# The sample's caches in whole key rows of 2 KB, with one key load through a weight slot

## The chip, the cores and the metric

The kernel runs on one core of a Trainium2 chip. The metric is device time in microseconds of one launch. Each core has five engines with their own instruction streams: TensorE (PE, with its weight loads as PEld), VectorE (DVE), ScalarE (ACT), GpSimd (POOL) and SyncE (SP). Here SyncE issues nearly all plain DMAs, in the order of its program, and GpSimd issues the indirect ones (the gathers).

## The reference

One layer of a streaming encoder, for a prompt of 256 frames and a sample of 8 streams with 16 new frames each, all in float32. The sample attends to caches of 128 past keys per stream. The parts that matter here:

```python
kg, vg = k[sel], v[sel]                                  # branch A: top-k keys by an indexer
logits = einsum('qhd,qkhd->qhk', qx, kg) * scale         # 8 heads of 64
oA = einsum('qhk,qkhd->qhd', softmax(logits), vg)
s = einsum('cqhd,ckhd->chqk', qc, kb) * HEAD_DIM ** -0.5 # branch B: band of chunks, with a bias
oB = einsum('chqk,ckhd->cqhd', softmax(s + bias), vb)
x = x + (sigmoid(gA) * (oA @ w_br_a) + sigmoid(gB) * (oB @ w_br_b)) @ w_out
x = x + PEER(RMSNorm(x))     # 16384 experts; q = h @ w_pq picks 128 of them per token,
                             # dots with rows of u, then a weighted sum of rows of v
```

The inputs cache_a_k, cache_a_v, cache_b_k and cache_b_v have the shape (1, 8 streams, 128 keys, 8 heads, 64): for one stream and key, the 8 heads are 512 values or 2 KB in a row.

## The kernel before

The 384 tokens are three tiles of 128: "first" and "second" (the prompt) and "sample" (8 streams of 16). In the code the lanes are A, B and C. Tile first runs its attention ahead of everything. Then a long loop begins: GpSimd gathers, for each tile, the 128 rows of u that its tokens need (one indirect DMA takes one row of 4 KB for each of 128 tokens, 512 KB), 384 in all, then 128 rows of v for the sample, into a ring of 6 places. VectorE multiplies each row with the tile's h2 (line 1748, the signal row_used lets the next gather go). For the two prompt tiles the sum over rows of v is done on TensorE instead: a dense table of weights (16384 experts by 128 tokens) is built (lines 997 to 1004, 1347, 1735) and multiplied with all of v (line 1362, "dense product"), streamed by SyncE in blocks of 512 KB. The second table is begun after gathered row 256.

Between the rows the other work of tiles second and sample is laid out by hand. The tables SECOND_AT, SAMPLE_AT, QUERY and ROUTE give each step a position: one unit of position is four gathered rows, so VectorE reaches position m after 4m + 2 rows. VectorE, ScalarE and TensorE each run through all positions in order, with the same list of generators at each; only VectorE is paced by rows. TensorE and ScalarE run as far ahead as the semaphores allow, and wait in order. At one position TensorE takes the attention of the sample first, then its gates, then queries of the second tile.

Weights (2 MB each) come through two slots, ring0 (slot 0) and a part of the arena (slot 1), in the order of the list LOADS, which also says which slot. A load waits until the last use of the load that had its slot before (`last_use`). For the second tile these are gate0 to gate3, br_a, br_b, out0, out1 and the four query weights pq0 to pq3; then the same for the sample.

The sample's attention goes by four pairs of heads in each branch (`hp`, 128 columns). For each pair SyncE loads the keys of all streams, 128 keys by 8 streams by 128 columns, into one of the two places of `raw` (`cache_load("k", n)`, n from 0 to 7), and the values into `vc` or, for the last two, into `raw`. The source of such a load is runs of 512 bytes. TensorE transposes a pair's keys (line 1148, by the helper at line 1034), ScalarE copies them to kcT (line 744), and TensorE scores the pair (lines 1155 and 1162, signal sample_pair_scored). The queries for the scores are laid apart by streams in `qm`, which has two places: on VectorE

```python
v.wait_ge(to(C, "pair_scored"), m - 1)
signal(streams_apart(qm[:, m % 2, :], C.qT[br][:, hp, :]), "qm_ready")
```

copies pair m of 0 to 7 one position ahead of its score (line 1415 is the helper's). Then VectorE takes the softmax of a branch (lines 1561 or 1574, 1578, then 1583 two positions later), and TensorE transposes the probabilities and multiplies with the values (lines 1200 and 1206, signal sample_pv_done). Query n of the second tile is two halves of two runs of 16 matmuls (line 1310) and a score matmul (line 1319).

Of the kernel before, what the change touches and what calls it, by code (L numbers as in the profile page):

```python
# [15 lines left out]
P = 128  # L16
# [91 lines left out]
SAMPLE_AT = dict(index_heads=5.5, heads_a=12, index=16.5, select=21, score_a=[21.5, 22.5, 23.5, 24], soft_a=26,  # L108
                 values_a=[27.5, 28, 28.5, 29.5], heads_b=26.5, score_b=[29.5, 31, 32.5, 33.5], soft_b=36.5,
                 values_b=[39, 39.5, 40.5, 41], gates=[34, 35, 38, 41], gate_copy=[37.5, 37.5, 38.5, 41.5],  # L110
                 branch=[44.5, 46.5], merge=48, out=[49.5, 51.5], scale=53.5, h2=55)
# [3 lines left out]
FIRST = -9  # L115
QUERY = dict(first=[-8, -4, -3, -2], second=[25, 27, 29, 31], sample=[55.5, 57.5, 59, 61])

# [35 lines left out]
def build(nc, i, o):  # L153

    with ExitStack() as ctx:
# [81 lines left out]
        tmp_late = part(0, 2048)  # L237
        raw = part(0, 2048).rearrange("p (s b c) -> p s b c", s=2, b=STREAMS)
        kT = [chunks(part(2048 + 1024 * n, 1024), PAIRS) for n in range(2)]
        kcT = part(2048, 2048).rearrange("p (s b c) -> p s b c", s=2, b=STREAMS)  # L240
        hT_first = chunks(part(4096, 1024), DC)
        v_first = [part(5120 + 512 * n, 512) for n in range(2)]
        cikT = part(4096, 1024).rearrange("p (b c) -> p b c", b=STREAMS)

        vc = part(4096, 2048).rearrange("p (s b c) -> p s b c", s=2, b=STREAMS)
        hT_second = chunks(part(6144, 1024), DC)
# [129 lines left out]
        LOADS += [("late", name, n % 2) for n, name in enumerate(NAMES7)]  # L376
        LOADS += [(owner, name, (n + 1) % 2) for owner in ("second", "sample") for n, name in enumerate(REST)]

# [3 lines left out]
        def last_use(n):  # L382

            owner, name, _ = LOADS[n]
            if name in NAMES7:
                return f"{owner}_group_done", (NAMES7.index(name) + 1) * (2 if owner == "late" else 1)
            if name[:2] == "br":
                return f"{owner}_branches_done", "ab".index(name[3]) + 1
            k = int(name[-1]) + 1
            return {"gate": (f"{owner}_gate_done", k), "out": (f"{owner}_out_done", k),  # L390
                    "pq": (f"{owner}_query_done", QG * k)}[name[:-1]]

        def weights_dram(name):
            for group_name, c0, c in GROUPS:
                if name == group_name:
                    return i["w_in"][:, c0:c0 + c].rearrange("(k p) c -> p k c", p=P)
# [61 lines left out]
        def _(sp):  # L458
# [53 lines left out]

            def cache_load(what, n):

                br, hp = divmod(n, PAIRS)
                src = i[f"cache_{'ab'[br]}_{what}"][0].rearrange("b k h d -> k b (h d)")[:, :, hp * P:hp * P + P]
                if n >= 2:

                    b2, hp2 = divmod(n - 2, PAIRS)
                    if what == "k":  # L520
                        sp.wait_ge(to(C, "transposed"), batch(C, "cache", b2, hp2, 1) + 1)
                    elif n < 6:
                        sp.wait_ge(to(C, "pv_done"), b2 * PAIRS + hp2 + 1)
                    else:
                        sp.wait_ge(to(C, "transposed"), batch(C, "cache", 1, hp, 1) + 1)
                dst = raw if what == "k" or n >= 6 else vc
                sp.dma_start(dst[:, n % 2], src).then_inc(S(f"{what}cache_in{n % 2}"), 16)

# [26 lines left out]
            for name in ("gate2", "gate3", "br_a"):  # L555
                weights("second", name)
            sp.wait_ge(to(GL, "heads_ready"), 4)
            cache_load("k", 0)
            cache_load("k", 1)
            weights("second", "br_b")  # L560

            sp.wait_ge(to(B, "logits_read"), 2)
            load_bias(bias[:, 1], P, 127, "sample_bias_in")
            for name in ("out0", "out1"):
                weights("second", name)

            sp.wait_ge(to(B, "pv_done"), 2 * PAIRS)
            sp.wait_ge(to(C, "index_done"), 1)
            cache_load("v", 0)
            cache_load("v", 1)  # L570
            cache_load("k", 2)
            cache_load("k", 3)
            weights("second", "pq0")
            weights("second", "pq1")
            cache_load("k", 4)
            cache_load("k", 5)
            weights("second", "pq2")
            cache_load("v", 2)
# [12 lines left out]

# [137 lines left out]
        def _(act):  # L729
# [71 lines left out]
            def steps(L):  # L801
# [23 lines left out]
                for br in range(2):  # L825
                    ab = "ab"[br]
                    if L is C:
                        for hp in range(PAIRS):
                            yield at["score_" + ab][hp]
                            n = br * PAIRS + hp  # L830
                            if n == 0:
                                act.wait_ge(to(B, "logits_done"), 2)
                            for half in range(2):
# [106 lines left out]
            def dense_weights(t):  # L940
# [10 lines left out]
                def put(g):  # L951
# [7 lines left out]
                    elif t == 0 and first == 4 * TOKENS:  # L959
                        act.wait_ge(to(C, "pair_scored"), 2 * PAIRS)  # L960
                    elif t == 0 and first == 12 * TOKENS:
                        act.wait_ge(to(C, "logits_read"), 2)
                    elif t == 0 and first == 0:
                        act.wait_ge(to(C, "pv_done"), 2 * PAIRS)
                    elif t == 0 and first == 22 * TOKENS:
# [57 lines left out]
        def _(pe):  # L1023
# [110 lines left out]
            def scores(L, br):  # L1134
# [7 lines left out]
                for hp in range(PAIRS):  # L1142
                    n = br * PAIRS + hp
                    if L is C:
                        yield AT["sample"]["score_" + "ab"[br]][hp]
                        pe.wait_ge(S(f"kcache_in{n % 2}"), 16 * (n // 2 + 1))
                        for half in range(2):
                            transposes(C, ("cache", br, hp, half), [raw[:, n % 2, b]
                                                                    for b in range(4 * half, 4 * half + 4)])
                        pe.wait_ge(to(C, "transposes_copied"), batch(C, "cache", br, hp, 1) + 1)  # L1150
                        pe.wait_ge(S("qm_ready"), n + 1)
# [17 lines left out]
            def values(L, br):  # L1169
# [9 lines left out]
                for hp in range(PAIRS):  # L1179
# [6 lines left out]
                    n = br * PAIRS + hp  # L1186
                    cached = vc if n < 6 else raw
# [14 lines left out]
                    for b in range(STREAMS if L is C else 0):  # L1202
                        for odd in range(2):
                            out = bank[HD * odd:HD * odd + HD, hp * P + b * NEW:hp * P + b * NEW + NEW]
                            p0 = odd * 2 * P + b * NEW
                            ins = pe.matmul(out, cached[:, n % 2, b, HD * odd:HD * odd + HD], probT[:, hp % 2, p0:p0 + NEW],
                                            start=False, stop=b == STREAMS - 1, skip_group_check=True)
# [600 lines left out]
```

## Time and profile before

| what | value |
|---|---|
| median of three runs | 1311.64 us (1308.47 to 1312.94) |
| profiled execution | 1311.09 us, its span 1309.3 us |
| TensorE busy | 1086.3 us, 83% of the span |
| VectorE busy | 952.7 us, 73% |
| GpSimd busy | 665.7 us, 51% |
| ScalarE busy | 318.5 us, 24% |
| bytes moved by DMA | 460.63 MB, mean 352 GB/s |
| chain that ended last | DMA 39%, PE 25%, DVE 17%, ACT 8%, POOL 4% |

Busy times are those of instructions that the hardware profiler recorded in one execution; the DMA figures are of the core's 16 DMA engines. The shares are means over stages with quite different limits, so the stages have to be read one by one.

### The profile page before, as it was taken

What the parts mean: (1) busy time and instruction counts of PE and PEld (TensorE: products, weight loads), DVE (VectorE), ACT (ScalarE), POOL (GpSimd) and SP (SyncE); (2) the same over time, 40 slices, a digit from 0 to 9 for tenths busy, and PEclk for the clock granted to TensorE, in tenths of its full rate; (3) what the DMA queues carried; (4) which work ended last, traced back from release to release, by engine and by line L of the source; (5) the groups of instructions that cost most, each with busy time, mean ns of one, the idle gap of its engine ahead of it and who ended that gap; (6) DMA issues with size and microseconds to landing.
All of it is one profiled execution on the core that took longest, in us unless ns stands there. A gap on an engine that the chain in (4) does not pass through costs nothing.

```text
span 1309.3 us, 12979 instructions
## 1 busy us (share of the span) xinstructions
PE 1086.3 (83%) x4321; PEld 725.8 (55%) x4321; DVE 952.7 (73%) x2063; ACT 318.5 (24%) x844; POOL 665.7 (51%) x570
## 2 busy tenths in 40 slices
PE   6899999897768668564787737799999999999997
PEld 3344673443334567332456736666666666666665
DVE  3621288987699798996887999988966566666666
ACT  1332123232411212031556539920000000000000
POOL 2200058357465665566687565567644554444442
PEclk9999998998979879686887977789999999999999
DMA  9986589859999999999999987789999999999998
GB/s 334 359 304 228 208 307 363 335 204 381 354 372 340 393 331 382 375 382 349 369 375 328 367 314 248 231 309 405 401 410 410 409 410 409 410 409 409 409 409 332
DMA packets 167348, 460.63 MB, mean 352 GB/s; under 512 B 14913, under 2 KB 36849, under 8 KB 167025
## 3 DMA queue, kind: packets, MB, share of 16 engines
q0 software_dynamic: 74784, 271.66, 54.7%
q1 hardware_dynamic: 92496, 188.14, 38.8%
q8 instruction: 34, 0.56, 0.2%
q14 instruction: 34, 0.27, 0.1%
HBM read 453.41 MB, written 6.34 MB: 351 GB/s over the span
## 4 chain that ended last, share of the span: by engine, by line
DMA 39%; PE 25%; DVE 17%; ACT 8%; POOL 4%; SPq 4%; issue 3%; DVEq 0%; ACTq 0%; POOLq 0%
DMA rows_ring<-in_peer_v,expert 16%; DMA rows_ring<-in_peer_u,expert 13%; DVE rows_ring L1748 7%; PE accumA L1062 5%; POOL rows_ring L711 4%; PE accumB L1062 3%; DMA ring<-in_w_in 3%; ACT hot L997 3%; DVE x L1753 2%; PE accumB L1083 2%; PE wide L1310 2%; DMA arena<-in_cache_b_k 2%; PE wide L1222 2%; DMA arena<-in_w_out 2%; ACT arena L744 2%
## 5 line engine op out<-in xcount | busy, mean ns | idle before, releaser
L711 POOL DMA_INDIRECT rows_ring<-in_peer_u,expert x384 | 497.3, 1295 | 335.6 <-DVE dots L1748 240.6
L1748 DVE CUSTOM_DVE_ANT_0 rows_ring<-rows_ring,arena 128x1024 f32<-128x1024 f32 x384 | 459.6, 1224 | 119.3 <-DMA rows_ring<-in_peer_u,expert 116.5
L1362 PE MATMUL wide<-ring,arena 128*128 128x512 f32 x1024 | 441.9, 594 | 0.7 <-issue 0.7
L1362 PEld LDWEIGHTS wide<-ring,arena 128*128 128x128 f32 x1024 | 302.4, 296 | 139.8 <-issue 4.0
L1753 DVE SCALAR_TENSOR_TENSOR x<-rows_ring,dots,x 128x1024 f32<-128x1024 f32 x128 | 164.4, 1285 | 94.3 <-DMA rows_ring<-in_peer_v,expert 93.7
L711 POOL DMA_INDIRECT rows_ring<-in_peer_v,expert x128 | 125.7, 982 | 136.9 <-DVE x L1753 126.5
L1034 PE MATMUL transB<-ident,arena 128*128 128x128 f32 x165 | 31.1, 315 | 45.5 <-ACT arena L744 17.0
L744 ACT ACTIVATE arena<-transB 128x512 f32<-128x512 f32 (+2 forms) x44 | 24.7, 564 | 126.6 <-PE transB L1034 126.6
L1034 PEld LDWEIGHTS transB<-ident,arena 128*128 128x128 f32 x165 | 21.2, 159 | 53.7 <-ACT arena L744 19.6
L1347 PE MATMUL accumA<-arena,hot 128*128 128x128 f32 x128 | 23.0, 337 | 28.6 <-ACT arena L1000 18.4
L1062 PE MATMUL accumA<-ring,arena 128*128 128x512 f32 (+1 forms) x96 | 41.7, 593 | 5.2 <-DMA ring<-in_w_in 3.2
L626 POOL TENSOR_SCALAR ssx<-ssx 128x1 f32<-128x1 f32 x6 | 1.3, 212 | 87.6 <-ACT rows_ring L732 78.8
L1062 PE MATMUL accumA<-arena 128*128 128x512 f32 x80 | 40.8, 670 | 5.4 <-ACT accumA L782 2.7
L1310 PE MATMUL wide<-arena 128*128 128x128 f32 x320 | 41.0, 293 | 0.8 <-ACT arena L744 0.8
L1000 ACT ACTIVATE arena<-arena,turned 128x128 f32<-128x128 bf16 x128 | 41.7, 399 | 0.0
L1310 PEld LDWEIGHTS wide<-arena 128*128 128x128 f32 x320 | 40.6, 210 | 1.0 <-issue 1.0
L997 ACT ACTIVATE hot<-iota,turned 128x128 f32<-128x128 f32 x128 | 40.6, 392 | 0.0
L1347 PEld LDWEIGHTS accumA<-arena,hot 128*128 128x128 f32 x128 | 20.5, 242 | 32.2 <-issue 32.2
L1735 DVE TENSOR_SCALAR gain<-iota,turned 128x128 f32<-128x128 f32 x128 | 35.7, 364 | 3.4 <-PE accumA L1347 3.4
L1347 PE MATMUL transA<-gain,hot 128*128 128x128 f32 x128 | 27.7, 384 | 12.0 <-ACT hot L1004 11.8
L1347 PE MATMUL transA<-arena,hot 128*128 128x128 f32 x128 | 20.5, 310 | 19.1 <-issue 15.2
L1347 PE MATMUL accumA<-gain,hot 128*128 128x128 f32 x128 | 25.2, 358 | 12.7 <-ACT hot L1004 12.7
(297 smaller groups left out, 1410.1 us busy)
## 6 DMA issues: line engine op xcount, KB each, us to landing
ring<-in_peer_v SPq DMA_DIRECT2D x128, 512.0 KB, 6.8
arena<-in_w_in SPq DMA_DIRECT2D x15, 2048.0 KB, 15.7
ring<-in_w_in SPq DMA_DIRECT2D x9, 2048.0 KB
arena<-in_w_pq SPq DMA_DIRECT2D x7, 2048.0 KB, 17.4
ring<-in_w_pq SPq DMA_DIRECT2D x5, 2048.0 KB
arena<-in_w_out SPq DMA_DIRECT2D x4, 2048.0 KB, 14.3
arena<-in_w_br_a SPq DMA_DIRECT2D x3, 2048.0 KB, 13.2
ring<-in_w_br_b SPq DMA_DIRECT2D x3, 2048.0 KB
```

Of the source, the lines that this page charges most:

```text
L711: pool.indirect_dma_start(rowbuf[:, n % ROWS, :], None, u_rows if n < U_ROWS else v_rows, index).then_inc(S(f"rows{n % ROWS}"), 16)
L744: ins = act.activation(dst, src, ACT.Copy)
L997: act.activation(hot2[:, n % 2, j * P:j * P + P], iota[:, :], ACT.Abs, bias=turned[:, 1, tok:tok + 1]).then_inc(S("apart"), 1)
L1000: ins = act.activation(hot1[0][:, g % 2, j * P:j * P + P], both[:, g % 2, 0, :, j], ACT.Copy, scale=turned[:, 2, tok:tok + 1])
L1034: ins = pe.transpose(L.trans[n % count][:, m * P:m * P + P], src, ident[:, :])
L1062: ins = pe.matmul(accum[u % 2][:, 0:GROUPS[g][2]], L.hT[:, c, :], slot_weights(G.name, name)[:, c, :], start=c == 0, stop=c == DC - 1)
L1310: ins = pe.matmul(L.query_banks[k % 2][:, 0:P], slot_weights(L.name, f"pq{q}")[:, c, k * P:k * P + P], L.h2T[:, c, :], start=c == 0, stop= ...
L1347: ins = pe.matmul(built[(g + 1) % 2][:, j * P:j * P + P], hot2[:, n % 2, j * P:j * P + P], hot1[t][:, n % 2, j * P:j * P + P], start=True, ...
L1362: return pe.matmul(wide[:, 2 * t + half, :], dense[t][:, :, b], vblock[:, b % VBLOCKS, half * 512:half * 512 + 512], start=b == 0, stop=b ...
L1735: ins = v.tensor_scalar(hot1[t][:, n % 2, j * P:j * P + P], iota[:, :], turned[:, 0, tok:tok + 1], turned[:, 2, tok:tok + 1], ALU.is_equal ...
L1748: v.tensor_tensor_reduce(row, row, h2[:, t, :], 1.0, 0.0, ALU.mult, ALU.add, dots[:, t, k:k + 1]).then_inc(S("row_used"), 1)
L1753: v.scalar_tensor_tensor(out=x1[:, SAMPLE, :], in0=row, scalar=dots[:, SAMPLE, k:k + 1], in1=x1[:, SAMPLE, :], op0=ALU.mult, op1=ALU.add). ...
```

## The change

The four heads' pairs of a cache are no longer loaded apart. A load now takes whole key rows of 2 KB. Branch B's keys become one load of 2 MB, listed in LOADS as ("sample", "keys_b") for slot 0, after query weight pq1; query weight pq3 of the second tile moves from slot 0 to slot 1. Branch A's keys, branch A's values and branch B's values go one after the other through one place of 4096 values, `cached`, in four loads of two streams each. kcT moves to where `raw` was. The order of SyncE's program, some waits of ScalarE, and positions of the sample's branch B scores, softmax, values and gates, and of the second tile's query 3, change with it.

```diff
-                 values_a=[27.5, 28, 28.5, 29.5], heads_b=26.5, score_b=[29.5, 31, 32.5, 33.5], soft_b=36.5,
-                 values_b=[39, 39.5, 40.5, 41], gates=[34, 35, 38, 41], gate_copy=[37.5, 37.5, 38.5, 41.5],
+                 values_a=[27.5, 28, 28.5, 29.5], heads_b=26.5, score_b=[31.5, 32.5, 33.5, 34.5], soft_b=37,
+                 values_b=[39.5, 40, 40.5, 41], gates=[35, 36.5, 38.5, 41], gate_copy=[38, 38, 39, 41.5],
-QUERY = dict(first=[-8, -4, -3, -2], second=[25, 27, 29, 31], sample=[55.5, 57.5, 59, 61])
+QUERY = dict(first=[-8, -4, -3, -2], second=[25, 27, 29, 32], sample=[55.5, 57.5, 59, 61])
...
-        raw = part(0, 2048).rearrange("p (s b c) -> p s b c", s=2, b=STREAMS)
-        kcT = part(2048, 2048).rearrange("p (s b c) -> p s b c", s=2, b=STREAMS)
+        kcT = part(0, 2048).rearrange("p (s b c) -> p s b c", s=2, b=STREAMS)
-        vc = part(4096, 2048).rearrange("p (s b c) -> p s b c", s=2, b=STREAMS)
+        cached = part(2048, 4096).rearrange("p (b c) -> p b c", b=STREAMS)
...
-        LOADS += [(owner, name, (n + 1) % 2) for owner in ("second", "sample") for n, name in enumerate(REST)]
+        LOADS += [("second", name, (n + 1) % 2) for n, name in enumerate(REST[:-1])] + [("second", REST[-1], 1)]
+        LOADS += [("sample", "keys_b", 0)] + [("sample", name, (n + 1) % 2) for n, name in enumerate(REST)]
...
+            if name == "keys_b":
+                return "sample_transposed", batch(C, "cache", 1, PAIRS - 1, 1) + 1
...
+            def cache_load(n, pairs=range(PAIRS)):
+                src = i["cache_" + ("a_k", "a_v", "b_v")[n]][0].rearrange("b k h d -> k b (h d)")
+                for m in pairs:
+                    if n == 0:
+                        sp.wait_ge(*[(to(B, "logits_done"), 2), (to(B, "logits_done"), 2), (to(C, "index_done"), 1),
+                                     (to(B, "pv_done"), 2 * PAIRS)][m])
+                    elif n == 1:
+                        sp.wait_ge(to(C, "transposed"), batch(C, "cache", 0, PAIRS - 1, 1) + 1)
+                    else:
+                        sp.wait_ge(to(C, "pv_done"), PAIRS)
+                    sp.dma_start(cached[:, 2 * m:2 * m + 2, :], src[:, 2 * m:2 * m + 2, :]).then_inc(S("cache_in"), 16)
...
-            sp.wait_ge(to(GL, "heads_ready"), 4)
-            cache_load("k", 0)
-            cache_load("k", 1)
+            cache_load(0, [0, 1])
             weights("second", "br_b")
             sp.wait_ge(to(B, "logits_read"), 2)
             load_bias(bias[:, 1], P, 127, "sample_bias_in")
-            for name in ("out0", "out1"):
-                weights("second", name)
-            sp.wait_ge(to(B, "pv_done"), 2 * PAIRS)
-            sp.wait_ge(to(C, "index_done"), 1)
-            cache_load("v", 0)
-            cache_load("v", 1)
-            cache_load("k", 2)
-            cache_load("k", 3)
+            cache_load(0, [3])
+            weights("second", "out0")
+            weights("second", "out1")
+            cache_load(0, [2])
             weights("second", "pq0")
             weights("second", "pq1")
-            cache_load("k", 4)
-            cache_load("k", 5)
+            cache_load(1)
             weights("second", "pq2")
-            cache_load("v", 2)
-            cache_load("v", 3)
+            weights("sample", "keys_b")
+            cache_load(2)
             weights("second", "pq3")
-            cache_load("v", 4)
-            cache_load("v", 5)
-            cache_load("k", 6)
-            weights("sample", "gate0")
-            cache_load("k", 7)
-            for name in ("gate1", "gate2", "gate3"):
+            for name in ("gate0", "gate1", "gate2", "gate3"):
                 weights("sample", name)
-                if name == "gate1":
-                    cache_load("v", 6)
-                    cache_load("v", 7)
...
-                        act.wait_ge(to(C, "pair_scored"), 2 * PAIRS)     # ScalarE, a group of the dense table
+                        act.wait_ge(to(C, "pv_done"), 2 * PAIRS)
...
-                        pe.wait_ge(S(f"kcache_in{n % 2}"), 16 * (n // 2 + 1))
+                        if br:
+                            weights_wait(pe, "sample", "keys_b")
+                        else:
+                            pe.wait_ge(S("cache_in"), 64)
+                        stored = slot_weights("sample", "keys_b") if br else cached
...
-                        pe.wait_ge(S(f"vcache_in{n % 2}"), 16 * (n // 2 + 1))
+                        pe.wait_ge(S("cache_in"), 64 * (br + 2))
```

## Rows read from the trace of the kernel before

**Rows 1.** The page's first line.

```profile
span 1309.3 us, 12979 instructions
```

**Rows 2.** Busy by stage: stretch, its length, engines' busy us, clock, DMA share, GB/s.

```profile
340.00:600.00 260.00, 181.93 (x1324) 127.86 (x1323) 228.27 (x596) 58.15 (x129) 156.83 (x114) 0.83 0.99 363
600.00:777.00 177.00, 115.72 (x630) 89.88 (x628) 148.77 (x329) 87.27 (x223) 116.71 (x90) 0.81 0.96 353
777.00:860.00 83.00, 53.83 (x259) 45.85 (x259) 79.30 (x215) 75.31 (x198) 50.61 (x39) 0.71 0.76 245
860.00:1303.00 443.00, 441.93 (x1024) 302.43 (x1024) 297.03 (x440) 6.67 (x10) 224.24 (x213) 1.00 1.01 402
20.00:60.00 40.00, 34.45 (x115) 15.50 (x113) 28.12 (x76) 8.38 (x15) 9.34 (x12) 1.00 1.04 397
...
486.00:522.00 36.00, 31.00 (x336) 28.74 (x332) 32.11 (x101) 8.96 (x20) 21.18 (x17) 0.95 1.04 365
```

**Rows 3.** VectorE's waits, 340 to 600 us: total us, times, longest.

```profile
DVE rows_ring L1748 <- DMA rows_ring<-in_peer_u,expert: 22.4, 20, 3.6
DVE arena L1597 <- PE transA L1222: 2.8, 1, 2.8
DVE arena L1574 <- PE wide L1162: 1.2, 1, 1.2
```

**Rows 4.** The page's DMA issues: count, KB each, median us to landing.

```profile
arena<-in_cache_a_k SPq DMA_DIRECT2D x4, 512.0 KB, 16.6
```

**Rows 5.** SyncE's DMA issues in order of time: start, length of the issue.

```profile
394.05 0.37 SPq L467 DMA_DIRECT2D ring<-in_w_out  x1
...
486.78 0.58 SPq L467 DMA_DIRECT2D ring<-in_w_pq  x1
...
508.67 3.45 SPq L467 DMA_DIRECT2D arena<-in_w_in  x1
512.16 5.47 SPq L527 DMA_DIRECT2D arena<-in_cache_b_k  x1
```

**Rows 6.** TensorE's instructions in order of time: start, us; idle before, with its releaser.

```profile
441.54 3.78 PE L1310 MATMUL accumA<-arena 128*128 128x128 f32 x16 [4.43 <-DMA arena<-in_w_pq]
445.12 3.12 PE L1310 MATMUL transA<-arena 128*128 128x128 f32 x16
...
474.49 1.11 PE L1034 MATMUL transB<-ident,arena 128*128 128x128 f32 x4 [8.01 <-DVE arena L1583]
...
481.92 1.95 PE L1310 MATMUL transA<-arena,ring 128*128 128x128 f32 x16
...
495.03 1.06 PE L1206 MATMUL accumB<-arena 128*64 128x16 f32 x32
...
507.75 0.60 PE L1034 MATMUL transB<-ident,arena 128*128 128x128 f32 x4
...
510.85 1.95 PE L1162 MATMUL wide<-arena 64*128 64x128 f32 x32
512.73 2.05 PE L1310 MATMUL accumA<-arena,ring 128*128 128x128 f32 x16
...
541.14 1.11 PE L1034 MATMUL transB<-ident,arena 128*128 128x128 f32 x4 [11.74 <-DMA arena<-in_cache_b_k]
```

**Rows 7.** VectorE's instructions in order of time.

```profile
450.66 2.29 DVE L1561 SCALAR_TENSOR_TENSOR arena<-wide,arena 128x2048 f32<-128x2048 f32 x1
472.14 2.29 DVE L1583 TENSOR_TENSOR arena<-arena,rowinv 128x2048 f32<-128x2048 f32 x1
...
514.78 0.23 DVE L1415 COPY arena<-arena 128x128 f32<-128x128 f32 x1
...
521.85 0.19 DVE L1685 SCALAR_TENSOR_TENSOR expert<-keys 128x32 uint32<-128x32 f32 x1
...
549.06 2.48 DVE L1574 SCALAR_TENSOR_TENSOR arena<-wide,arena 128x1024 f32<-128x1024 f32 x2 [1.23 <-PE wide L1162]
```

**Rows 8.** The loads of w_pq, 2 MB each: time to landing, least, median, most.

```profile
DMA to landing us min/median/max: 7.9/17.4/25.7
```

More of the change, by code:

```diff
@@ L393, in weights_dram @@
         def weights_dram(name):
+            if name == "keys_b":
+                return i["cache_b_k"][0].rearrange("b k h d -> k b (h d)")
             for group_name, c0, c in GROUPS:
@@ L511, in load_tables @@
                 load_bias(new_bias[:, :, :], NEW, 255, "new_bias_in")
[L513 to L523, printed above, removed]
-                    else:
-                        sp.wait_ge(to(C, "transposed"), batch(C, "cache", 1, hp, 1) + 1)
-                dst = raw if what == "k" or n >= 6 else vc
-                sp.dma_start(dst[:, n % 2], src).then_inc(S(f"{what}cache_in{n % 2}"), 16)
+            def cache_load(n, pairs=range(PAIRS)):
[6 more added lines that the diff above has]
+                        sp.wait_ge(to(C, "transposed"), batch(C, "cache", 0, PAIRS - 1, 1) + 1)
+                    else:
+                        sp.wait_ge(to(C, "pv_done"), PAIRS)
+                    sp.dma_start(cached[:, 2 * m:2 * m + 2, :], src[:, 2 * m:2 * m + 2, :]).then_inc(S("cache_in"), 16)
             for name in ("bq", "bk"):
@@ L831, in steps @@
                             if n == 0:
-                                act.wait_ge(to(B, "logits_done"), 2)
+                                act.wait_ge(to(GL, "heads_ready"), 4)
                             for half in range(2):
@@ L959, in put @@
                     elif t == 0 and first == 4 * TOKENS:
-                        act.wait_ge(to(C, "pair_scored"), 2 * PAIRS)
+                        act.wait_ge(to(C, "pv_done"), 2 * PAIRS)
                     elif t == 0 and first == 12 * TOKENS:
                         act.wait_ge(to(C, "logits_read"), 2)
-                    elif t == 0 and first == 0:
-                        act.wait_ge(to(C, "pv_done"), 2 * PAIRS)
                     elif t == 0 and first == 22 * TOKENS:
@@ L1145, in scores @@
                         yield AT["sample"]["score_" + "ab"[br]][hp]
-                        pe.wait_ge(S(f"kcache_in{n % 2}"), 16 * (n // 2 + 1))
+                        if br:
[3 more added lines that the diff above has]
+                        stored = slot_weights("sample", "keys_b") if br else cached
                         for half in range(2):
-                            transposes(C, ("cache", br, hp, half), [raw[:, n % 2, b]
+                            transposes(C, ("cache", br, hp, half), [stored[:, b, hp * P:hp * P + P]
                                                                     for b in range(4 * half, 4 * half + 4)])
@@ L1186, in values @@
                     n = br * PAIRS + hp
-                    cached = vc if n < 6 else raw
                     if L is C:
-                        pe.wait_ge(S(f"vcache_in{n % 2}"), 16 * (n // 2 + 1))
+                        pe.wait_ge(S("cache_in"), 64 * (br + 2))
                     for odd in range(2):
@@ L1205, in values @@
                             p0 = odd * 2 * P + b * NEW
-                            ins = pe.matmul(out, cached[:, n % 2, b, HD * odd:HD * odd + HD], probT[:, hp % 2, p0:p0 + NEW],
+                            ins = pe.matmul(out, cached[:, b, hp * P + HD * odd:hp * P + HD * odd + HD],
+                                            probT[:, hp % 2, p0:p0 + NEW],
                                             start=False, stop=b == STREAMS - 1, skip_group_check=True)
```

## The prediction

> **What bounds the kernel now.** I read the busy times by stage first [rows 2]. From 860 us on TensorE is busy 441.9 of 443 us on the dense product of the expert values, and the DMA engines are full (share 1.01, 402 GB/s). That stage cannot shrink by this change, and it starts when the second table of dense weights is put, which itself starts after gathered row 256. So what counts is how soon VectorE gets through the first 256 gathered rows: every microsecond won or lost on VectorE between 340 and 777 us should shift the end by as much. Between 340 and 600 us, where all cache loads lie, VectorE is busy 228.3 of 260 us and the DMA engines are full as well (0.99). Its own idle time is then the thing to explain, and the waits of VectorE in that stretch [rows 3] explain most of it: 22.4 us for gathered rows that had not landed, 2.8 us for a branch product, and only 1.2 us for anything made of cached keys (line 1574, the softmax of branch B). TensorE did wait 11.7 us for the last key load [rows 6], and the chain that ended last passes through that load, but what stood behind it on VectorE was 1.2 us. So the visible stall is almost worthless; the change must earn its time in the gathered rows.
>
> **What is removed and its price.** Sixteen loads of 512 KB in runs of 512 bytes [rows 4] become thirteen of the same 8 MB in runs of 2 KB. TensorE, ScalarE and VectorE do the same work on the same shapes. What the shorter runs cost is not shown alone, so I bound it. From below: the stretch with cache loads moved 363 GB/s at a share of 0.99, the one without 353 at 0.96 [rows 2], that is 367 and 368 GB/s per full share, so nothing. From above: the weight-only stretch (20 to 60 us, all 2 KB runs) moved 397 at 1.04, or 382 per share. 363 GB/s times 260 us is 94.4 MB, which is 257 us at 367 and 247 us at 382: 10 us of DMA time. Only the 22.4 us of row waits can turn that into VectorE time. I take the middle, 5 us, because the row waits sit in stretches where the engines are full, yet weights alone keep them full there too. Bounds 0 and 10; 22.4 if every row wait went.
>
> The Trainium skill, page "DMA: Bandwidth & Descriptors", Specifications, sets the smallest transfer at full rate at 512 bytes. By that rule the old runs were at full rate already, the 5 us would be 0 and the sum would be 1323 us. The equal 367 and 368 agree with it; the 382 speaks against it.
>
> The 1.2 us at line 1574 goes, since all keys of branch B now come in one load well ahead of position 37.
>
> **What is added: a later query weight.** This is the step that decides. Query load pq3 used to go to slot 0 as soon as query 1 had been multiplied: issued at 486.78, long before its use at 512.73 [rows 5, 6]. Now keys_b takes slot 0 at that moment and pq3 goes to slot 1, behind pq2, so it waits until query 2 is done. It also stands in SyncE's program behind the four value loads of branch B, which wait for the fourth pair of branch A's values. In times of the trace before: query 1 is done at 483.9 (481.92 + 1.95), so keys_b (2 MB) goes out at 484. The fourth pair of values ends at 496.1, so the branch B values (2 MB) go out at 496. Query 2's second half no longer has scores ahead of it (they move from 29.5 to 31.5) and so runs at 496 to 500 (two runs of 1.95), and pq3 (2 MB) goes out at 500.5.
>
> How fast do these 6 MB land? From 486 to 522 us the engines moved 365 GB/s, 13.1 MB, of which 17 gathered rows of 512 KB (POOL's 17 instructions) are 8.9 MB [rows 2]; 4.2 MB or 117 GB/s was left for SyncE's queue. If the bigger runs lift the total to the 400 of the last stage, 152 GB/s is left, and 2.1 MB takes 13.8 us. keys_b lands at 498, the values at 512, pq3 at about 525.
>
> **What stands behind it.** On TensorE the first half of query 3 (position 32) is in order ahead of the second pair of branch B scores (32.5); before, pair two came first (both at 31). So that pair waits for pq3. After an idle stretch the first query half took 3.8 + 3.1 us instead of 1.95 + 1.95 [rows 6], so 525 becomes 532. A pair costs 5 us (507.75 to 512.8), so pair two is scored at 537. On VectorE, the copy of the query for pair four at line 1415 waits for just that signal (sample_pair_scored 6), because the two buffers of qm are used in turn. It stood at position 32.5 and ran at 514.78, 2 us after the signal; now it is at 33.5, right after the routing step that ends at 522.0 [rows 7]. VectorE would therefore stop from 522 to 537: 15 us, and all gathered rows stop with it. While it stops, the row ring fills and the gathers leave the DMA engines to pq3, so I take 13. Bounds: with the fastest landing of such a load, 7.9 us [rows 8], pq3 is there at 508.5, the pair is scored at about 518 and the stop is 0; with two loads at the 17.4 us median behind each other from 496, it is 531, 543 and 21 us.
>
> **Edits that I cost at nothing.** Branch A's keys stand earlier in SyncE's program. The last of them, streams 4 and 5, go out behind out1, which went out at 394.05 [rows 5]: 2.6 MB at 152 GB/s is there at about 411, and four pairs of 5 us with out1's product between them end before 450.66, when VectorE asks for them [rows 7]. Branch A's values go out when the last key is transposed, some 20 us ahead of 450.66, and the first of them is multiplied after the transposes at 474.49 [rows 6]. The sample's gate 0 gets its slot 1 only when query 3 is done, at about 541 instead of the 508.67 of before, and lands near 555; TensorE was held until 541.14 by the old key load and had a pair to score after it [rows 5, 6], so gate 0 and what follows starts some 6 to 9 us later than before. What covers it is that VectorE asks for nothing from the gates before position 46; without that cover up to 9 us would be lost there. ScalarE's changed waits ask for earlier signals, or for ones that belong to position 41 when asked at 46.
>
> **Sum.** 1311.1 us (the profiled execution; span 1309.3 [rows 1]) + 13 for the stop at line 1415 - 1.2 for line 1574 - 5 of row waits = 1317.9, say 1318. The median of the three runs before is 1311.6, half a microsecond above the profiled one. Something like 0.3%, 4 us, is what a measurement of this kernel can tell from no change.
>
> **The rivals.**
> Pq3 comes in time, and the change does what it says. For it: SyncE's queue shares the engines with nothing else once the gathers stop, and the fastest landing is 7.9 us. Against it: two other 2 MB loads are ahead. 1311.1 - 1.2 - 5 = 1305, faster. It decides once pq3 lands before about 511.
> The DMA engines are the true bound of 340 to 600: all 22.4 us of row waits go, in spite of the stop. For it: the share of 0.99. 1311.1 + 13 - 1.2 - 22.4 = 1300.5.
> The longer runs bring nothing to the gathers (the 367 and 368): 1311.1 + 13 - 1.2 = 1323. The rule of the skill named above would have it so.
> The stop is small, some 5 us, and cancels against the gain: 1310, no change.
>
> **How the numbers follow.** Forecast 0.50, own range 1313 to 1326 (a stop of 8 to 21), in which 0.12 lies below 1315.6; pq3 in time 0.20; DMA bound 0.07; nothing for the gathers 0.13; cancelling 0.10. Faster: 0.20 + 0.07 = 0.27. Same: 0.10 + 0.12 = 0.22. Slower: 0.38 + 0.13 = 0.51. The range goes from 1303, a little under the rival in time, to 1326, the stop of 21 us with the gain; it leaves out the DMA-bound case and some tails.
>
> **What would show it.** A wait of VectorE of some 13 us at line 1415 for TensorE's score matmul of line 1162, about 45 to 50 us after branch A's softmax ends at line 1583; before it a wait of TensorE at line 1310 for in_w_pq; pq3 issued after the branch B values and landing some 25 us later; no wait for the cache loads at line 1034; row waits between 340 and 600 down to some 17 us. The dense product would start some 7 us later than 860 and take the same 442 us. If line 1415 shows no wait, the forecast is wrong and the time is near 1305; if the wait is there but the dense product starts no later, the rows have given it back.

## The result, and the profile after

The changed kernel takes 1319.99 us (median of 20 runs), the kernel before 1308.70 us on the same chips (20 runs): a ratio of 1.0075, 95% interval 1.0052 to 1.0097. It is slower, by some 10 us. The two medians alone lie 11.3 us apart; the ratio leaves out one run of the changed kernel that fell in a slow state. The profiled executions say the same: a span of 1318.3 us against 1309.3 [rows 1].

VectorE's waits come first, since the prediction put all the change there. The columns are those of [rows 3]: the wait and its releaser, total us, times, longest; the stretch is 340 to 600 us again.

```profile
DVE arena L1402 <- PE wide L1149: 21.9, 2, 19.8
DVE rows_ring L1735 <- DMA rows_ring<-in_peer_u,expert: 16.9, 14, 4.0
DVE arena L1584 <- PE transA L1209: 2.4, 1, 2.4
```

Line 1402 of the new file is the old 1415, the copy of a pair's query (the file is 13 lines shorter there); 1149 is the old 1162, 1735 the old 1748, 1584 the old 1597. The wait named in the prediction stands at the head, larger than it said, and the 1.2 us of the softmax (old line 1574) are gone. The row waits are down from 22.4 to 16.9 us, but this stretch holds fewer rows than before, so like must be set beside like below.

SyncE's issues, in order of time (start, length of the issue), answer to [rows 5]:

```profile
484.85 0.37 SPq L471 DMA_DIRECT2D ring<-in_cache_b_k  x1
...
497.08 1.91 SPq L528 DMA_DIRECT2D arena<-in_cache_b_v  x4
501.77 0.37 SPq L471 DMA_DIRECT2D arena<-in_w_pq  x1
544.15 0.37 SPq L471 DMA_DIRECT2D arena<-in_w_in  x1
```

TensorE's instructions around it (start, us; idle before with its releaser) answer to [rows 6]; line 1297 is the query product, 1017 the key transposes, 1149 the scores of a pair:

```profile
499.79 1.95 PE L1297 MATMUL transA<-arena 128*128 128x128 f32 x16
...
506.20 1.95 PE L1149 MATMUL wide<-arena 64*128 64x128 f32 x32
...
529.11 3.78 PE L1297 MATMUL accumA<-arena 128*128 128x128 f32 x16 [20.95 <-DMA arena<-in_w_pq]
532.68 2.93 PE L1297 MATMUL transA<-arena 128*128 128x128 f32 x16
535.45 0.60 PE L1017 MATMUL transB<-ident,ring 128*128 128x128 f32 x4
...
538.40 1.95 PE L1149 MATMUL wide<-arena 64*128 64x128 f32 x32
```

And VectorE, where the routing step ends at 520.7 and the next instruction, the query copy of pair four, begins 19.8 us later [rows 7]:

```profile
520.48 0.19 DVE L1672 SCALAR_TENSOR_TENSOR expert<-keys 128x32 uint32<-128x32 f32 x1
540.47 0.23 DVE L1402 COPY arena<-arena 128x128 f32<-128x128 f32 x1 [19.80 <-PE wide L1149]
```

The reader is to see one thread through three engines: pq3 goes out at 501.77 behind the values, lands at 529.1; TensorE stands still for 20.95 us at the first half of query 3; pair two is behind it in TensorE's order; VectorE's copy waits for pair two.

Busy time by stretch (columns as in [rows 2]) shows what the DMA engines did meanwhile:

```profile
502.00:521.00 19.00, 4.53 (x52) 3.87 (x52) 18.12 (x61) 5.02 (x8) 11.51 (x10) 0.73 1.04 399
521.00:530.00 9.00, 0.90 (x4) 0.90 (x5) 0.00 (x0) 0.00 (x0) 0.68 (x1) 0.50 0.66 259
530.00:541.00 11.00, 9.62 (x80) 9.03 (x80) 0.53 (x2) 1.53 (x4) 0.00 (x0) 0.79 0.00 0
```

Once VectorE stops, GpSimd issues no new gather: 259 GB/s until pq3 is there, then nothing for 11 us. TensorE, idle since 508, is granted 0.50 of its clock (1.2 of 2.4 GHz) from 521 to 530, and the first half of query 3 takes 3.78 + 2.93 us instead of the 2.05 + 1.95 us of before.

Where the time stays and where it is given back can be read from the time at which VectorE is done with gathered row n, that is the end of the n-th instruction of line 1748 (before) or 1735 (after), us:

| row | 64 | 120 | 136 | 144 | 160 | 176 | 200 | 256 | 296 |
|---|---|---|---|---|---|---|---|---|---|
| before | 352.4 | 485.6 | 520.6 | 538.2 | 580.0 | 611.1 | 659.7 | 776.8 | 862.2 |
| after | 350.6 | 485.6 | 519.3 | 555.5 | 593.5 | 621.9 | 670.0 | 787.5 | 872.8 |
| difference | -1.8 | 0.0 | -1.4 | +17.3 | +13.5 | +10.9 | +10.3 | +10.7 | +10.6 |

The stop adds 18.7 us between rows 136 and 144, and by row 176 the difference is 6.4 us smaller: rows 144 to 176 take 66.4 us after, 72.8 before. That is not shown to be the stop giving back. Two kernels below that have no stop take nearly as little there, 67.4 us (positions alone) and 67.7 (query 3 late). Like set beside like, from 340 us to row 176 (at 611 before, at 622 after), the row waits are

```profile
DVE rows_ring L1748 <- DMA rows_ring<-in_peer_u,expert: 27.8, 24, 3.6
```

before and

```profile
DVE rows_ring L1735 <- DMA rows_ring<-in_peer_u,expert: 19.6, 18, 4.0
```

after; from row 64 on they are 23.8 and 15.6 us, 8.2 less. The account from row 64 to 176 in these two executions: 21.9 at line 1402, less 8.2 of row waits, less 1.2 at the softmax, less 0.4 at line 1584: 12.1 us. The rows say 12.7 (from -1.8 to +10.9). The dense product then starts at 870.47 instead of 860.2, 10.3 us later, and with 1.3 us less from there to the end the span's 9.0 is left. Other executions are done with row 64 up to 5 us earlier and 7 us later than the kernel before, so the single microseconds of this account belong to these two.

### The profile page after: what moved, and what is told of

Its sections match the earlier page's. It is cut to its first block, busy times and chain, and to the rows that moved or that the text cites. A ratio compares the mean times of both kernels' runs of the same rounds, so it can differ in the third digit from the quotient of the medians.

```text
span 1318.3 us, 12975 instructions
## 1 busy us (share of the span) xinstructions
PE 1084.8 (82%) x4321; PEld 725.6 (55%) x4321; DVE 953.1 (72%) x2063; ACT 318.7 (24%) x844; POOL 667.2 (51%) x570
## 4 chain that ended last, share of the span: by engine, by line
DMA 37%; PE 22%; DVE 21%; POOL 8%; ACT 7%; issue 4%; SPq 1%; DVEq 0%; ACTq 0%; POOLq 0%
DMA rows_ring<-in_peer_v,expert 16%; DMA rows_ring<-in_peer_u,expert 12%; DVE rows_ring L1735 9%; POOL rows_ring L696 8%; PE accumA L1045 4%; DMA ring<-in_w_in 3%; PE accumB L1045 3%; ACT hot L980 2%; DVE x L1740 2%; PE wide L1297 2%; DMA arena<-in_w_pq 2%; PE accumB L1066 2%; ACT hot L987 1%; ACT arena L729 1%; DMA bias_rows<-arena 1%
## 5 line engine op out<-in xcount | busy, mean ns | idle before, releaser
L1017 PE MATMUL transB<-ident,arena 128*128 128x128 f32 x133 | 25.1, 315 | 35.8 <-ACT arena L729 17.6
L1017 PEld LDWEIGHTS transB<-ident,arena 128*128 128x128 f32 x133 | 17.0, 158 | 42.8 <-ACT arena L729 19.0
L1334 PE MATMUL accumA<-gain,hot 128*128 128x128 f32 x128 | 28.2, 389 | 14.4 <-ACT hot L987 14.4
L1045 PEld LDWEIGHTS accumA<-ring,arena 128*128 128x128 f32 x96 | 20.4, 218 | 26.6 <-issue 17.8
## 6 DMA issues: line engine op xcount, KB each, us to landing
ring<-in_peer_v SPq DMA_DIRECT2D x128, 512.0 KB, 6.7
arena<-in_w_pq SPq DMA_DIRECT2D x8, 2048.0 KB, 11.6
```

The source lines that it names most:

```text
L1017: ins = pe.transpose(L.trans[n % count][:, m * P:m * P + P], src, ident[:, :])
L1045: ins = pe.matmul(accum[u % 2][:, 0:GROUPS[g][2]], L.hT[:, c, :], slot_weights(G.name, name)[:, c, :], start=c == 0, stop=c == DC - 1)
L1334: ins = pe.matmul(built[(g + 1) % 2][:, j * P:j * P + P], hot2[:, n % 2, j * P:j * P + P], hot1[t][:, n % 2, j * P:j * P + P], start=True, ...
```

## The experiments

All ratios are to the kernel before, run on the same chip, with 95% intervals. A single run of one of these kernels scatters by some 0.7% either way, so differences of a few microseconds rest on medians, and the waits are read from one profiled execution each.

### The order on TensorE alone: query 3 behind the pair

```
-QUERY = dict(..., second=[25, 27, 29, 32], ...)
+QUERY = dict(..., second=[25, 27, 29, 33.5], ...)
```

> The changed kernel with one number other: the second tile's query 3 stands at position 33.5 instead of 32, so that on TensorE three pairs of branch B scores come ahead of it; loads, slots and order of SyncE as changed. Theory (VectorE stops because pair two is scored behind a query whose weight lands late): the 19.8 us wait at line 1402 falls below 2 us, TensorE still waits for the query weight but nothing of VectorE stands behind it, and the time goes to 1302 to 1308 us, below the kernel before. Rival (the loads themselves, 2 KB runs and their new order in SyncE's queue, hold the gathers up): the time stays at 1316 or more.

1309.80 us, ratio 0.9989 (0.9963 to 1.0016). VectorE's waits, 340 to 620 us, then TensorE's first use of pq3:

```profile
DVE rows_ring L1735 <- DMA rows_ring<-in_peer_u,expert: 27.3, 21, 5.2
DVE arena L1584 <- PE transA L1209: 1.9, 1, 1.9
```

```profile
530.72 2.49 PE L1297 MATMUL accumA<-arena 128*128 128x128 f32 x16 [3.18 <-DMA arena<-in_w_pq]
```

pq3 is there no sooner (530.7), yet line 1402 waits for nothing and the loss is gone. So the lateness of pq3 costs only through what stands behind it. And with the stop gone, the rest of the change is worth little: 1.5 us by the medians, the interval of the ratio on both sides of 1. The 1302 to 1308 expected was too low: no gain is left to see.

This kernel also shows what a stop is worth, as it differs from the changed one in a single number. VectorE waits 21.9 us at line 1402 there and not at all here. The times are 0.86% apart (1.0075 and 0.9989), some 11 us, and the profiled spans 13.1 us (1318.3 and 1305.2). Over rows 64 to 176 alone the two executions are 20.5 us apart (271.4 and 250.9), but the changed kernel was done with row 64 5.8 us sooner. Six executions without the long stop (before, and five of these experiments) are done with row 64 between 347.9 and 358.9 us, but with row 176 between 606.0 and 611.8: most of a lead at row 64 is lost without any stop. That the stop is paid only in part because it falls on such a lead is argued from these few executions, not shown.

### The load in time: pq3 ahead of branch B's values

```
+            weights("second", "pq3")
             cache_load(2)
-            weights("second", "pq3")
```

> The changed kernel with one order other: query weight pq3 is issued ahead of the four value loads of branch B instead of behind them. Theory (each 2 MB in front costs about 13 us of landing): pq3 lands some 12 us sooner, near 516 instead of 529, the wait at line 1402 shrinks from 19.8 to some 7 us, and the time to about 1310. Rival (the late issue of pq3 alone, and the gathers beside it, set its landing): the wait stays at 15 us or more and the time at 1318.

1307.18 us, ratio 0.9982 (0.9955 to 1.0009). The time is a little under the 1310 expected. With 2 MB fewer in front, pq3 lands 14.5 us sooner:

```profile
514.63 3.78 PE L1297 MATMUL accumA<-arena 128*128 128x128 f32 x16 [7.12 <-DMA arena<-in_w_pq]
```

VectorE's waits, 340 to 620 us:

```profile
DVE rows_ring L1735 <- DMA rows_ring<-in_peer_u,expert: 24.0, 19, 4.1
DVE arena L1402 <- PE wide L1149: 7.7, 2, 4.3
DVE x L1598 <- PE transA L1272: 3.9, 1, 3.9
```

The wait of 19.8 becomes 4.3, less than the 7 expected; the other 3.4 at line 1402, and line 1598, belong to branch A's keys around 425 us. From the other side, this shows the same cause.

### The positions alone, on the kernel before

```
-    score_b=[29.5, 31, 32.5, 33.5], soft_b=36.5, values_b=[39, 39.5, 40.5, 41], gates=[34, 35, 38, 41], ...
+    score_b=[31.5, 32.5, 33.5, 34.5], soft_b=37, values_b=[39.5, 40, 40.5, 41], gates=[35, 36.5, 38.5, 41], ...
-    QUERY ... second=[25, 27, 29, 31]
+    QUERY ... second=[25, 27, 29, 32]
```

> The kernel before with only the positions of the change (scores of branch B, softmax, values, gates, query 3 at 32): loads, slots and runs as before. Theory (the order on TensorE costs nothing when the query weight is there early): no wait of VectorE above 3 us at the copy of line 1415, and the time within 4 us of the kernel before, 1305 to 1313. Rival (the positions cost the time by themselves): 1317 or more.

1309.17 us, ratio 0.9989 (0.9962 to 1.0016). No wait at the query copy, although query 3 stands before pair two here as well: its weight is in time (it lands at 511.6 us and is used at 512.0). VectorE's waits, 340 to 620 us:

```profile
DVE rows_ring L1748 <- DMA rows_ring<-in_peer_u,expert: 29.2, 25, 4.5
DVE arena L1597 <- PE transA L1222: 2.8, 1, 2.8
```

The new order by itself costs nothing that can be measured. From row 64 to 176 the row waits are 19.7 us here, against 23.8 before, with the same loads.

### The late slot alone, with the old loads

To the kernel above, pq3 goes to slot 1; the caches keep their 16 loads in runs of 512 bytes.

```
-LOADS += [(owner, name, (n + 1) % 2) for owner in ("second", "sample") for n, name in enumerate(REST)]
+LOADS += [("second", name, (n + 1) % 2) for n, name in enumerate(REST[:-1])] + [("second", REST[-1], 1)]
+LOADS += [("sample", name, (n + 1) % 2) for n, name in enumerate(REST)]
```

> The kernel before with the positions of the change and one thing more: query weight pq3 goes to slot 1, as in the change; every cache load is as before, in runs of 512 bytes by pairs. Theory (the late query weight ahead of pair two is enough): TensorE waits 10 us or more for in_w_pq ahead of query 3, VectorE waits 8 to 20 us at line 1415, and the time is 1316 to 1326. Rival (it takes the whole key rows of the change): no such wait, and 1305 to 1313 as with the positions alone.

1314.09 us, ratio 1.0020 (1.0001 to 1.0040). VectorE's waits from row 64 to row 176 (357.7 to 620.8 us):

```profile
DVE rows_ring L1749 <- DMA rows_ring<-in_peer_u,expert: 16.0, 14, 3.2
DVE arena L1416 <- PE wide L1163: 9.4, 1, 9.4
DVE arena L1575 <- PE wide L1163: 3.7, 1, 3.7
```

TensorE's first half of query 3 in this kernel (line 1311):

```profile
524.32 3.60 PE L1311 MATMUL accumA<-arena 128*128 128x128 f32 x16 [9.76 <-DMA arena<-in_w_pq]
```

The stop is there without the new loads (line 1416 is the query copy). The 3.7 us come by another way: gate 0 waits for the same slot and goes out at 538.25 instead of the 512.30 of the positions alone, and branch B's last keys stand behind it in SyncE's program.

The time is below the 1316 to 1326 expected, a miss in size, and why stays open. The profiled execution was the slowest of the twelve (1320.64) and lies 13.8 us above the profiled one of the positions alone (1306.82). Over the same rows, 64 to 176, it takes 9.4 us longer (263.2 and 253.8): 13.1 us of new waits (9.4 + 3.7) less 3.7 us of row waits (19.7 to 16.0). The medians are 4.9 us apart (1314.09 and 1309.17), and how long VectorE waits in a median execution was not profiled. That the late slot makes the wait is shown; what the wait costs by itself is not.

### Both cures, and branch A's keys ahead

First the two cures together (query 3 at 33.5, its load ahead of the values).

> The changed kernel with both repairs: query 3 at 33.5, and pq3 issued ahead of branch B's values. Theory: no wait of VectorE for branch B scores; if the remaining waits for scored pairs of branch A (0 to 7 us, they differ from one execution to another) stay, the time is 1303 to 1308 us. Rival (the gathers pace the stretch by themselves, so that a repaired wait comes back as a wait for rows): the same as either repair alone, 1307 to 1310.

1308.36 us, ratio 0.9961 (0.9939 to 0.9983): faster than before by more than the interval. But the interval overlaps those of either cure alone, so that the two together bring more than one is not shown. Then, in addition, branch A's last keys go out ahead of the out product's second weight, because line 1402 still had 2 to 3 us near 430 us in some executions, for pairs whose keys came late:

```
+            cache_load(0, [2])
             weights("second", "out1")
-            cache_load(0, [2])
```

> As the kernel with both repairs, and the last quarter of branch A's keys is issued ahead of out1 instead of behind it. Theory (the wait for branch A's second pair, and of out1's product behind the first, comes from that load landing at 408 to 412): TensorE no longer waits for in_cache_a_k, VectorE's waits at lines 1402 and 1598 near 425 us vanish (2 to 7 us in the runs so far), the time falls by 1 to 4 us below the kernel with both repairs. Rival (they are covered by row waits that follow): no difference.

1302.56 us, ratio 0.9933 (0.9908 to 0.9958), the fastest version here: 0.67% under the kernel before, where the changed kernel is 0.75% above it. Its interval overlaps that of the two cures, so what this last step brings by itself is not settled. Its profiled execution was its slowest (1314.65), so it is read for its waits alone, VectorE's, 340 to 620 us:

```profile
DVE rows_ring L1735 <- DMA rows_ring<-in_peer_u,expert: 27.3, 21, 4.1
DVE arena L1561 <- PE transA L1017: 6.4, 1, 6.4
DVE arena L1584 <- PE transA L1209: 2.3, 1, 2.3
```

Line 1402 waits no more, neither near 430 nor at 540, though it did not in the execution with query 3 late either. The 6.4 us end at 340.41, at the edge of the stretch, in the second tile's softmax of branch B; the kernel before has 6.1 us at the same place (333.88), so they are no part of the change.

### What the length of the runs is worth

First attempt: in the kernel with query 3 late, each cache load is cut in four by pairs of heads, which makes runs of 512 bytes.

```
-sp.dma_start(cached[:, 2*m:2*m+2, :], src[:, 2*m:2*m+2, :])
+for hp in range(PAIRS):
+    part4 = slice(hp * P, hp * P + P)
+    sp.dma_start(cached[:, 2*m:2*m+2, part4], src[:, 2*m:2*m+2, part4])
```

> The kernel with query 3 at 33.5, but every cache load in runs of 512 bytes again (each load cut in four by head pairs; same bytes, same places, same order). Theory (long runs relieve the gathers by some 5 us): 4 to 6 us slower than the same kernel with 2 KB runs, row waits between 340 and 600 us up by as much. Rival (512 byte runs move at the full rate): within 2 us of it. If they cost 10 us, the upper bound of the prediction holds.

1321.36 us, ratio 1.0089 (1.0056 to 1.0122): 11.6 us above query 3 late, more than the 4 to 6 expected. But this has four times as many loads too. The control was meant to be as many loads in runs of 2 KB, cut by 32 partitions:

```
+    part4 = slice(hp * 32, hp * 32 + 32)
+    sp.dma_start(cached[part4, 2*m:2*m+2, :], src[part4, 2*m:2*m+2, :])
```

> The control of the kernel with short runs: query 3 at 33.5, and each cache load cut in four as there, but by rows of keys (32 partitions each), so that the runs stay 2 KB and the number of loads is the same as with short runs. Theory (the length of the runs made the short-run kernel 11 us slower): within 3 us of the kernel with query 3 at 33.5, 1307 to 1312. Rival (the number of loads made it slower): 1318 or more.

1340.80 us, ratio 1.0222 (1.0191 to 1.0252), a miss for every theory. The stretch 340 to 600 us:

```profile
340.00:600.00 260.00, 158.32 (x1119) 114.05 (x1119) 201.44 (x527) 46.98 (x108) 132.09 (x104) 0.77 0.95 316
```

The same stretch with whole loads (query 3 late):

```profile
340.00:600.00 260.00, 178.71 (x1324) 123.32 (x1323) 229.81 (x596) 58.24 (x129) 151.74 (x115) 0.85 0.98 372
```

333 GB/s per full share (316 at 0.95) stand against 380 (372 at 0.98). With as many loads as in the first attempt, and longer runs, this kernel is 19 us slower than that one, so loads over 32 partitions cost something by themselves, and this is no control. The Trainium skill, page "SBUF — State Buffer", section "Door 1: The DMA port swizzle", has 32 partitions in a row reach half of the 16 ports; the lower rate is in accord with that, but no run here takes it apart further.

The clean pair: 32 loads of one stream each, 256 KB over all 128 partitions, in both. In the one the place keeps a key's row together, in the other it is laid out by pairs of heads, so that the same load falls into runs of 512 bytes.

```
 for b in (2*m, 2*m+1):
     sp.dma_start(cached[:, b], src[:, b].rearrange("k (s c) -> k s c", s=PAIRS))
...
-cached = part(2048, 4096).rearrange("p (b s c) -> p b s c", ...)          # runs of 2 KB
+cached = part(2048, 4096).rearrange("p (m s b c) -> p m b s c", m=4, ...) # runs of 512 bytes
```

> A pair with the next kernel. Query 3 at 33.5; every cache load is one stream of 128 key rows (256 KB, 32 loads), runs of 2 KB on both sides. Theory: the number of loads at full height of 128 partitions costs little, so the time is that of the kernel with query 3 at 33.5, 1307 to 1312. Rival (more loads are slower by themselves): 1316 or more.

> The same 32 loads of one stream, in the same order, but the rows are laid out by head pairs in the core's memory, so each load moves in runs of 512 bytes; the computation reads the same values from there. Theory (run length): 4 to 12 us slower than the kernel with the same loads in 2 KB runs. Rival (512 byte runs move at the full rate): within 2 us of it.

Long 1309.52 us, ratio 0.9983 (0.9953 to 1.0012); short 1324.80 us, ratio 1.0114 (1.0078 to 1.0150). The same bytes in the same 32 loads cost 15.3 us more in short runs, above the 4 to 12 expected. SyncE's issues with long runs:

```profile
484.83 4.20 SPq L475 DMA_DIRECT2D ring<-in_cache_b_k  x8
497.06 3.66 SPq L535 DMA_DIRECT2D arena<-in_cache_b_v  x8
501.75 0.38 SPq L477 DMA_DIRECT2D arena<-in_w_pq  x1
```

and with short ones:

```profile
494.92 9.43 SPq L475 DMA_DIRECT2D ring<-in_cache_b_k  x8
507.14 16.67 SPq L535 DMA_DIRECT2D arena<-in_cache_b_v  x8
523.86 3.34 SPq L477 DMA_DIRECT2D arena<-in_w_pq  x1
```

The stretch 340 to 600 us, long first:

```profile
340.00:600.00 260.00, 180.26 (x1316) 123.72 (x1317) 226.31 (x592) 58.18 (x129) 153.53 (x115) 0.82 0.98 366
```

```profile
340.00:600.00 260.00, 163.81 (x1145) 115.05 (x1145) 215.91 (x572) 52.09 (x120) 144.17 (x109) 0.81 0.96 342
```

Per full share that is 373 against 356 GB/s; and the short loads hold SyncE itself, 16.67 us for eight issues instead of 3.66. pq3 goes out 22 us later; 10 us of that are there at keys_b already (494.92 and 484.83), the rest comes with these eight issues. VectorE pays at several places (columns as above, short runs, from row 64 to row 176, 350.5 to 621.8 us):

```profile
DVE rows_ring L1743 <- DMA rows_ring<-in_peer_u,expert: 20.0, 15, 4.1
DVE arena L1410 <- PE wide L1157: 8.7, 3, 4.5
DVE x L1606 <- PE transA L1280: 4.5, 1, 4.5
DVE rowinv L1577 <- ACT arena L837: 2.9, 1, 2.9
```

Over the same rows the execution with long runs has 16.1 us of row waits, 3.4 at line 1410, 2.2 at line 1606 and none at line 1577. VectorE is 8.2 us behind it by row 104 (455.5 and 447.3), where branch A's last keys land at 417.7 instead of 409.9, and 15.8 us by row 176 (621.8 and 606.0). So half of the loss is there by branch A's scores, and half comes after; how it divides between the slower engines and the held queue was not taken apart. The rule quoted in the prediction, that 512 bytes is enough for the full rate, does not carry here: the measurement decides. The section "Why small descriptors are slow (HBM only)" of the same page of the Trainium skill, "DMA: Bandwidth & Descriptors", speaks of three cycles on top of each packet's one per 32 bytes; by that, as an estimate, 19/16 against 67/64, 13% more for 8.4 MB that take 22.5 us at 373 GB/s, some 3 us. The sign is right; the 15.3 us is more.

## Why the prediction came out as it did, step by step

**The mechanism** held: the later slot, the order on TensorE, the two buffers of the query in turn, and VectorE standing behind them. Each link was broken by itself (order, time of the load) or made by itself (the slot, on top of the positions), and the wait went or came.

**The issue times** came within 1.3 us: keys_b 484.85 (484 said), values 497.08 (496), pq3 501.77 (500.5).

**The landing was too early: 525 said, 529.1 measured.** The 6.3 MB of keys_b, values and pq3 took 44.2 us from 484.85, or 142 GB/s, not 152: the 399 GB/s that I had assumed throughout came only after 502 (373 from 484.85 to 502). At 27.3 us from issue to landing this load took longer than any of before [rows 8]. The 152 itself was near by luck. I had taken each of POOL's 17 instructions for a row moved between 486 and 522 us, which left 117 GB/s. The DMA queues of the kernel before in that stretch (packets, MB, share; q0 holds the gathers, q1 SyncE's loads) say otherwise:

```profile
q0 software_dynamic: 2156, 7.83, 57.9%
q1 hardware_dynamic: 5727, 5.27, 45.2%
```

SyncE's queue already had 146 GB/s with short runs. The lift by longer runs that was to make 152 out of 117 is not there.

**The stop was mis-sized: 13 said, 19.8 at that place, and 21.9 with the 2.1 at 427 us.** 4.1 us are the landing, 1.3 VectorE's earlier arrival (520.7 for 522), and 2 had been taken off because the gathers were to leave the DMA engines to pq3. They did not: VectorE stopped only 8.4 us before pq3 landed, the engines moved less in that time (259 GB/s), and most of it was gathers already issued. The queues from 521 to 530 us:

```profile
q0 software_dynamic: 516, 1.85, 51.9%
q1 hardware_dynamic: 252, 0.48, 14.2%
```

From the landing to the copy it took 11.4 us for 12. 13 + 4.1 + 1.3 + 2 - 0.6 = 19.8. The upper bound of 21 held for the one wait and was passed by the sum.

**Branch A's keys were not free.** I had them at 411 and VectorE asking at 450.66; but the query copy asks earlier, and TensorE waited for the keys, which the prediction's signs had excluded (old line 1034, now 1017):

```profile
408.56 0.63 PE L1017 MATMUL transB<-ident,arena 128*128 128x128 f32 x4 [1.45 <-DMA arena<-in_cache_a_k]
```

```profile
427.07 0.23 DVE L1402 COPY arena<-arena 128x128 f32<-128x128 f32 x1 [2.08 <-PE wide L1149]
```

It is the same double buffer as at 540. I looked for the consumer of the whole (the softmax) and not for that of each pair. The size varies between executions: with query 3 late the same copy waits for nothing, with its load first for 3.4 us.

**The row waits: -5 said, -8.2 measured** over the same rows, but the reason given, the longer runs, is not borne out. From row 64 to 176 they are 23.8 us before, 19.7 with the positions alone, 17.5 with query 3 late and 15.6 in the changed kernel. Read from one execution each, 4.1 us go with the positions, old loads and all, a term the prediction did not have; 2.2 go with the loads and 1.9 with the stop. The 2.2 are not clear of the scatter: other executions with long runs and no long stop have 16.1 (32 loads) and 19.2 us (keys ahead). And by the medians positions alone and query 3 late are equal (0.9989 both).

**What the two errors did.** +6.8 was the sum of the terms, +12.1 measured; 1.8 us gained before row 64 and 1.3 from the dense product on bring the span's difference to +9.0. The predicted 1317.9 is a time and stands beside 1320.06 of the profiled execution and the median of 1319.99. That they are 2 us apart is in part luck: a stop 8.9 us longer than said, offset by row waits that fell further, mostly for other reasons than the one given, and by the two smaller amounts.

**The rivals.** Pq3 in time (1305) did not happen, and when it is made to happen the time is 1307 to 1310, since the longer runs bring little in this order. That longer runs bring nothing at all is wrong as a property of the loads (15 us in the clean pair) but nearly right against the kernel before; the time of 1320.0 lies between the forecast's 1317.9 and this rival's 1323 and does not part them. The kernel before already read in short runs, and the long ones in 32 loads gain nothing on it that can be measured (0.9983, interval across 1). A likely reason, argued and not shown, is that it loads pair by pair in the order of need, so that a slow load holds up one pair, where whole rows need every load before the first pair. My bounds of 0 to 10 us of DMA time left out the loads that follow in SyncE's queue. That the engines are the true bound (1300.5) is ruled out: through 11 us of the stop they moved nothing. The small stop that cancels (1310) did not come, though the kernel with the late slot alone is near to it.

**The gates** cost nothing that shows, as said: gate 0 goes out at 544.15 instead of 508.67, and from row 176 to row 296 the lag stays between 10.3 and 10.9 us.

## What to carry to other kernels

When a load moves to a place that comes free later, find its first consumer, then everything behind that consumer in its engine's order, and then every engine that waits for one of those, double buffers first; here one number (query 3 at 32 or at 33.5) was worth 0.86% of the time (1.0075 to 0.9989). A stop of the pacing engine can cost less than its length: 21.9 us of waits in one execution came to some 11 us by the medians. When waits of two kernels are compared, count over the same rows and not over the same microseconds. And price short runs also by what queues behind them on the issuing engine.

## What the runs showed of the hardware

- The same 32 loads of 256 KB cost 15.3 us more in runs of 512 bytes than of 2 KB, and hold SyncE 16.67 us instead of 3.66 for eight of them (9.43 instead of 4.20 for the eight before).
- With the cache loads cut over 32 partitions, four times as many, the stretch from 340 to 600 us moves 333 GB/s per full share instead of 380, and the kernel takes 31 us more (1340.8 for 1309.8); why was not taken apart.
- The DMA engines, at a share of 1.04 until VectorE stops, stand wholly idle 9 us later and for 11 us: GpSimd waits for VectorE to free a row of the ring, and SyncE for query 3 to free the slot.
- In the 9 us between, gathers already issued take 1.85 MB and SyncE's queue, in which pq3 is the only load left, 0.48 MB.
